# Stick-breaking scores: one float32 product each against three rounded passes over split queries and keys

### What is the reference?

```python
def _stick_breaking(q, k, v):
    seq = q.shape[2]
    scale = q.shape[-1] ** -0.5
    outs = []
    for blk in range(seq // QBLOCK):
        t0 = blk * QBLOCK
        t1 = t0 + QBLOCK
        z = jnp.einsum('bhtd,bhsd->bhts', q[:, :, t0:t1], k[:, :, :t1]) * scale
        mask = jnp.arange(t1)[None, :] < jnp.arange(t0, t1)[:, None]
        log1m = jnp.where(mask, -jax.nn.softplus(z), 0.0)
        suffix = lax.cumsum(log1m, axis=3, reverse=True)
        a = jnp.where(mask, jnp.exp(z + suffix), 0.0)
        outs.append(jnp.einsum('bhts,bhsd->bhtd', a, v[:, :, :t1]))
    return jnp.concatenate(outs, axis=2)
```

### What was edited?

The scores are no longer float32 products of `QE` and `KE`. For each pair ScalarE writes rounded copies of the queries and keys (`q_hi`, `k_hi`) into slots of `G[0]`, VectorE writes the rests (`q_rest`, `k_rest`) into `G[1]`, and TensorE adds three rounded passes for each product: high by high, query rest by high key, high query by key rest. Products go in twos, an even head's and an odd head's; each pass is done for both before the next. The third pass waits for the key rest. For pair 0 the four new operations stand ahead of the layer norm's roots (ScalarE) and of `scale_x` (VectorE); for pairs 1 to 3 the key copy and key rest stand among `st_copies` of the pair before.

```diff
             def st_scores(m):
-                def score(e_, i):
-                    b, c0, w, _ = score_at(4, e_, i)
-                    r = slice(64 * e_, 64 * e_ + 64)
-                    e.matmul(ps(b, c0, c0 + w), QE[r, m, 128 * i:128 * i + 128], KE[r, m, 0:w],
-                             start=True, stop=True).then_inc(sem["sqk"])
-
-                e.wait_ge(sem["kn"], m + 1)
+                def scores(*both):
+                    for n, (q, key) in enumerate(((0, 0), (1, 0), (0, 1))):
+                        if n == 2:
+                            e.wait_ge(sem["qk_l"], 2 * m + 2)
+                        for e_, i in both:
+                            b, c0, w, _ = score_at(4, e_, i)
+                            r = slice(64 * e_, 64 * e_ + 64)
+                            t = e.matmul(ps(b, c0, c0 + w), G[q][r, 4 + m, 128 * i:128 * i + 128], G[key][r, m, 0:w],
+                                         start=(n == 0), stop=(n == 2))
+                            if n == 2:
+                                t.then_inc(sem["sqk"])
+
+                e.wait_ge(sem["qk_l"], 2 * m + 1)
+                e.wait_ge(sem["qk_h"], 2 * m + 2)
                 for b in (2, 4):
                     open_bank(b)
-                score(0, 3)
-                score(1, 3)
+                scores((0, 3), (1, 3))
                 for b in (7, 5):
                     open_bank(b)
-                score(0, 1)
-                score(1, 2)
+                scores((0, 1), (1, 2))
                 open_bank(3)
-                score(0, 2)
-                score(1, 0)
-                score(0, 0)
+                scores((0, 2), (1, 0))
                 e.wait_ge(sem["sqk"], 8 * m + 3)
-                score(1, 1)
+                scores((0, 0), (1, 1))
...
+            def q_hi(m):
+                e.wait_ge(sem["eqk"], 2 * m + 1)
+                e.activation(G[0][:, 4 + m, :], QE[:, m, :], ACT.Copy).then_inc(sem["qk_h"])
+
+            def k_hi(m):
+                e.wait_ge(sem["kn"], m + 1)
+                e.activation(G[0][:, m, :], KE[:, m, :], ACT.Copy).then_inc(sem["qk_h"])
...
                 copy(0, PTE[:, 0, 0:512], ps(2))
                 copy(1, PTE[:, 0, 512:1024], ps(3))
+                if m < 3:
+                    k_hi(m + 1)
                 copy(4, PTE[:, :, 1024:1280], blocks(ps(7), 2))
...
                 hi(2)
+                q_hi(0)
+                k_hi(0)
                 for tt in range(4):
                     e.wait_ge(sem["ln"], 3 * tt + 3)
...
                     if m < 3:
                         even_sq(2 * m + 2)
+                        q_hi(m + 1)
                     hi()
...
+            def q_rest(m):
+                e.wait_ge(sem["qk_h"], 2 * m + 1)
+                e.tensor_tensor(G[1][:, 4 + m, :], QE[:, m, :], r32(G[0][:, 4 + m, :]),
+                                ALU.subtract).then_inc(sem["qk_l"])
+
+            def k_rest(m):
+                e.wait_ge(sem["qk_h"], 2 * m + 2)
+                e.tensor_tensor(G[1][:, m, :], KE[:, m, :], r32(G[0][:, m, :]), ALU.subtract).then_inc(sem["qk_l"])
...
                     e.tensor_copy(PTE[:, 1, 512 * g - 1024:512 * g - 512], ps(2 + g)).then_inc(sem["sptV"])
+                    if g == 2 and m < 3:
+                        k_rest(m + 1)
...
                 lo(2)
+                q_rest(0)
+                k_rest(0)
                 for k in range(3, KT):
                     scale_x(k)
...
                         else:
                             eu(0)
+                        q_rest(m + 1)
                         head_apply(m + 1)
                         st_copies(m)
```

### What did one profiled run look like?

How to read it: one execution, slowest core, us unless ns; L and a number is a source line. 1 busy time by engine, 2 the same in 40 slices (tenths; PEclk the granted TensorE clock), 3 DMA queues, 4 the chain that set the end, 5 groups by cost and what they waited for, 6 DMA issues and landing times.

```text
span 1809.8 us, 20638 instructions
## 1 busy us (share of the span) xinstructions
PE 1790.5 (99%) x8372; PEld 1468.5 (81%) x8372; DVE 959.0 (53%) x1396; ACT 725.4 (40%) x1124; POOL 19.5 (1%) x47
## 2 busy tenths in 40 slices
PE   6999999999999999999999999999999999999999
PEld 4787788888888888887888888887878888888887
DVE  8487646763434356677553434345746554434343
ACT  4455532442323244476342323244456442323231
POOL 0100000000000000000000000000000000000000
PEclk9999999999999999999999999999999999999999
DMA  8465454232223223212222323232221223232322
GB/s 330 127 194 196 164 165 138 87 112 93 95 93 104 94 93 130 92 47 70 94 93 93 105 93 98 91 102 86 89 82 58 86 89 106 93 105 94 102 93 73
DMA packets 55040, 196.77 MB, mean 109 GB/s; under 512 B 6417, under 2 KB 6929, under 8 KB 54946
## 3 DMA queue, kind: packets, MB, share of 16 engines
q1 hardware_dynamic: 52272, 187.72, 30.9%
q0 software_dynamic: 2384, 7.51, 1.5%
q10 hardware_dynamic: 290, 0.22, 0.0%
HBM read 193.28 MB, written 2.14 MB: 108 GB/s over the span
## 4 chain that ended last, share of the span: by engine, by line
PE 99%; DVE 1%; DMA 0%; ACT 0%; SPq 0%; issue 0%; DVEq 0%
PE ps L356 28%; PE ps L358 28%; PE ps L357 28%; PE ps L407 2%; PE ps L409 2%; PE ps L408 2%; PE ps L863 1%; PE ps L506 1%; PE ps L752 1%; PE ps L797 1%; PE ps L587 1%; PE ps L783 0%; PE ps L561 0%; PE ps L846 0%; DMA XT<-in_X 0%; PE ps L717 0%
## 5 line engine op out<-in xcount | busy, mean ns | idle before, releaser
L356 PE MATMUL ps<-R0h,WH 128*128 128x512 f32 x1248 | 491.8, 394 | 3.5 <-DVE R0l L1554 3.5
L358 PE MATMUL ps<-R0h,WL 128*128 128x512 f32 x1248 | 486.8, 390 | 0.0
L357 PE MATMUL ps<-R0l,WH 128*128 128x512 f32 x1248 | 486.4, 390 | 0.0
L994 ACT ACTIVATE WH<-RAW 128x1024 fp32r<-128x1024 f32 x298 | 314.2, 1055 | 405.4 <-PE ps L358 359.4
L1497 DVE TENSOR_TENSOR WL<-RAW,WH 128x1024 fp32r<-128x1024 f32 x298 | 364.2, 1223 | 192.1 <-ACT WH L994 187.9
L356 PE MATMUL ps<-R1h,WH 128*128 128x512 f32 x976 | 380.4, 390 | 0.0
L358 PE MATMUL ps<-R1h,WL 128*128 128x512 f32 x976 | 379.7, 389 | 0.0
L357 PE MATMUL ps<-R1l,WH 128*128 128x512 f32 x976 | 379.7, 389 | 0.0
L356 PEld LDWEIGHTS ps<-R0h,WH 128*128 128x128 f32 x1248 | 234.9, 188 | 55.9 <-DVE R0l L1554 3.9
L358 PEld LDWEIGHTS ps<-R0h,WL 128*128 128x128 f32 x1248 | 234.7, 188 | 49.4
L357 PEld LDWEIGHTS ps<-R0l,WH 128*128 128x128 f32 x1248 | 234.9, 188 | 48.2 <-issue 0.7
(11 more groups left out here) (299 smaller groups left out, 1298.9 us busy)
## 6 DMA issues: line engine op xcount, KB each, us to landing
RAW<-in_W SPq DMA_DIRECT2D x338, 512.0 KB, 3.3
ARENA<-in_W SPq DMA_DIRECT2D x12, 512.0 KB, 10.2
XT<-in_X SPq DMA_DIRECT2D x4, 512.0 KB, 8.8
ARENA<-bias_scratch POOLq DMA_DIRECT2D x8, 256.0 KB, 4.4
XT<-in_X POOLq DMA_DIRECT2D x8, 256.0 KB, 3.6
out_x<-XT SPq DMA_DIRECT2D x7, 256.0 KB, 2.0
ARENA<-bias_scratch POOLq DMA_DIRECT2D x8, 128.0 KB, 3.7
ARENA<-in_SGW POOLq DMA_DIRECT2D x1, 512.0 KB, 4.5
```

The lines of the kernel that those rows point to most:

```text
L356: e.matmul(ps(b), wh, hi, start=first, stop=False)
L357: e.matmul(ps(b), wh, lo, start=False, stop=False)
L358: return e.matmul(ps(b), wl, hi, start=False, stop=last)
L994: e.activation(slot(n)[0], src, ACT.Copy).then_inc(sem["w_hi"])
```

### What were the times without the change?

| what | value |
|---|---|
| median of three runs | 1811.39 us (1810.68 to 1811.71) |
| the profiled execution: its time, its span | 1811.6 us, 1809.8 us |
| TensorE matmul busy | 1790.5 us, 99% of the span |
| VectorE, ScalarE busy | 959.0 us (53%), 725.4 us (40%) |
| chain that ended last, by engine | PE 99%, DVE 1% |
| score products (L752), share of the chain | 1% |
| DVE subtraction 128x512 f32 to fp32r (L1533) | 692 ns |
| ACT activation 128x512 f32 (L1222) | 632 ns |

### Faster or slower?

Change in run time: +0.14%.

| | before | after |
|---|---|---|
| median of 22 runs | 1811.17 us (1810.46 to 1812.44) | 1813.72 us (1812.98 to 1814.41) |
| ratio after to before | | 1.0014, 95% interval 1.0007 to 1.002 |
| span of the profiled execution | 1809.8 us | 1811.6 us |
| TensorE, VectorE, ScalarE busy | 1790.5, 959.0, 725.4 us | 1790.9, 963.6, 729.5 us |

The kernel is 2.55 us, 0.14%, slower by the medians (1.3 to 3.6 us by the interval). In one place the diff printed above is wrong: in the changed kernel the key copy stands behind `copy(0, ...)` and ahead of `copy(1, ...)`, not behind `copy(1, ...)`.

The account below looks back on a forecast made before the run. TensorE was taken to bound the kernel, on 99% of the chain of waits. 1811.4 + 1.35 (three handovers) + 0.9 (stage 0) gave about 1813.6 us, range 1811.0 to 1816.5; faster 0.04, same 0.73, slower 0.23.

Parts of the forecast that it names:

- 0.9 us lost at pair 0: Stage 0: bank 4 opens about 1.4 us later, of which shorter scores return 0.5, leaving 0.9 us lost.
- 1.35 in three handovers: Handovers to stages 1 to 3: scores end about 0.45 us later in each, 3 x 0.45 = 1.35 us.
- The passes save at best 0.5 us a stage.: TensorE's four score stages: rounded passes in place of 2.39 us save at best 0.5 us each, 2 us in all.
- its 1.9 us: TensorE, one score stage: three passes over 2,560 columns at 0.22 us per 512, row halves side by side, about 1.9 us.
- Pair 0's bank 4 opens 1.4 us later.: Stage 0: two ScalarE copies add 1.25 us, two VectorE subtractions 1.38, against 1.23 to spare; bank 4 about 1.4 us later.
- A handover loses 0.45 us, since the key rest sits between VectorE's two copies.: Handovers to stages 1 to 3: key rest (0.69 us) opens bank 5 about 1.0 us later; scores end about 0.45 later.
- The key copy fits into ScalarE's 0.66 us of idle.: Handovers to stages 1 to 3, ScalarE: the key copy fits into 0.66 us of idle time.
- The strongest other side, that the two row halves do not run side by side in rounded passes: TensorE score stages: 3.3 us each instead of 1.9, 5.6 us more, 1819 us; any slower result had chance 0.23.

### Why was the prediction right in its sum, and where its steps missed?

The main cause: the copies and subtractions that split queries and keys stand, on ScalarE and VectorE, ahead of work that frees score banks, and TensorE waits for those banks and for the key rest itself: 0.96 us at pair 0, and in each handover 0.38 us for the key rest and 0.48 us for bank 5, where before it waited 0.38 us for a bank. The whole change took 1813.72 us against 1811.17. With these operations alone, and the float32 products kept, the kernel took 1814.48 us against 1811.57 for the kernel before on the same chip; with the three passes alone it took 1810.67 against the same 1811.57.

| stretch on TensorE, us | before | change | operations alone | passes alone |
|---|---|---|---|---|
| pair 0, first spatial load to first load behind the scores | 6.10 | 6.79 | 7.03 | 5.85 |
| handover, first transpose of the norm to first value load | 5.37 | 5.93 | 6.02 | 5.12 |

By this table the operations cost 0.94 us at pair 0 and 0.81 us in each handover (the change less the passes alone), and the passes return 0.25 us in each.

- The forecast was 1813.6 us: 0.9 us lost at pair 0 and 1.35 in three handovers. The trace has 0.69 and 3 x 0.55 = 1.65 us. That the sum held was in part luck: its errors offset each other.
- *The passes save at best 0.5 us a stage.* This term, which the sum used in full at pair 0, was twice too large: alone they saved 0.25. The forecast counted columns only, and its 1.9 us should have been 2.0: the longer products of the four twos make 1,536 columns, three passes 4,608, which is 1.98 us at 0.22 us for 512. Measured from the first load to the load of the next work it is 2.13 us (764.67 to 766.80 with the passes alone).
- *Pair 0's bank 4 opens 1.4 us later.* The first score load came 0.94 us later: the mechanism was right and the size too large. The two copies and two subtractions were entered at their recorded durations, 1.25 and 1.38 us. They put off what follows by less: the table load for the layer norm's roots starts 2.12 us behind the start of the weight rounding instead of 1.08, 1.04 us more, and the subtractions take 1.20 us from the first one's start to the next operation's (757.96 to 759.16). Less the 1.23 us that VectorE had to spare, about 1.0 us is left. Moving the four operations one weight chunk ahead, into idle time, brought the stage to 5.85 us, as with the passes alone.
- *A handover loses 0.45 us, since the key rest sits between VectorE's two copies.* Measured 0.55. Behind the norm's first transpose bank 5 came free 0.9 us later (1.0 was forecast), the second two products started 0.79 us later, and from there to the value products the passes took 1.44 us instead of 1.67. With the key rest taken out of the handovers the handover was 5.48 us, so 0.45 us came back; the other 0.36 of the 0.81 us were left.
- *The key copy fits into ScalarE's 0.66 us of idle.* This step failed. It rested on the diff printed ahead of it, which has the copy behind the copy out of bank 3. In the kernel it stands ahead of that copy and waits 0.51 us for the key's norm, which the query rest puts off, and two bank copies queue behind it. With the key rest gone, bank 7's copy ended 4.02 us behind the norm's first transpose against 3.65 with the passes alone, which is where the 0.36 us went. In the order that the diff printed, the time was the same with the key rest in place (5.92 us against 5.93), because VectorE's second copy came last. That order without the key rest, and a handover without the query rest, were not run, so the 0.36 us are not divided between the two.
- *The strongest other side, that the two row halves do not run side by side in rounded passes*, did not happen: the two halves' 512-column products show as one row of two, and in the change three passes over both took 0.77 us (764.42 to 765.19), where six products one behind the other would have taken 1.3 us at 0.22 us each. The Trainium skill, "TensorEngine Tiling (Array Packing)", section "Key Properties", says that different tiles can load weights and multiply in parallel; the trace agrees.

### What carries over to other kernels?

A cheaper form of a product is worth only what the busiest engine gains, here 0.25 us a stage, and its preparation must be priced in the queue of the engine that does it: look for what stands behind it there, and whether that frees a buffer. An operation that is put between two copies delays the second buffer by its own time and by what it waits for, even on an engine that is half idle: here VectorE's two copies took 2.07 us from the start of the first to the end of the second instead of 1.29. And taking out the operation that a wait ends on gives back only what lies above the next one: here 0.45 of 0.81 us. Read the order of a queue off the source twice before pricing idle time in it.

### What did the runs show that was not expected?

Neighbouring operations of one engine start sooner than their durations say. The two 128x512 copies on ScalarE, recorded at 0.62 us each, start 0.53 us apart, and the two 128x512 subtractions on VectorE, recorded at 0.68 and 0.69 us, start 0.60 us apart. For what such operations cost the work behind them, the distance of the starts is the better price.
